# A decoder layer on eight cores: a reordered front, from the load queue to the selection rounds

## What was changed

The SyncE queue is reordered. Blocks 4 to 7 are loaded last of the first stretch; blocks 14 and 15 go to the slots of `ada_side` that blocks 4 and 5 leave, and blocks 0 to 3 to `ada_raw` behind the pairs 8 to 15; `ada_product` takes the blocks in the order 4 to 15, 0 to 3. GpSimd makes the low halves 0 to 2 after the index scores, VectorE makes 3 to 7, between turns of the selection. TensorE computes the last `w_a` block by output tile, index and misc tiles first, with the index products between the key tiles. Products of own queries, values and keys change places. Gate sums 18 to 23 move: 18 and 19 among and after the index scores, 20 to 23 behind the masked scores. The diff, with the slot functions and the constant `ADA_BLOCKS = 16` left out:

```diff
@@ -409,57 +409,54 @@
             ada_load(15)
             wa_load(6)
             wa_load(7)
-            for kb in range(WV_SLOTS):
-                wv_load(kb)
             ada_load(16)
+            ada_load(17)
+            wv_load(0)
             wqo_load(0)
-            for n in range(17, 20):
+            wv_load(1)
+            ada_load(18)
+            wv_load(2)
+            wqo_load(1)
+            ada_load(19)
+            wqo_load(2)
+            for n in range(20, 23):
                 ada_load(n)
-            wqo_load(1)
-            wqo_load(2)
-            for n in range(20, ADA_DVE):
-                ada_load(n)
+            wv_load(3)
+            wqo_load(3)
+            wv_load(4)
+            wqo_load(4)
+            wqo_load(5)
             wout_load(0)
-            sp.wait_ge(S("a_done"), KB)
-            block_load(4)
-            wv_load(3)
-            block_load(5)
-            wv_load(4)
+            wv_load(5)
             wout_load(1)
-            wqo_load(3)
-            wout_load(2)
-            wqo_load(4)
-            block_load(6)
-            wqo_load(5)
-            sp.wait_ge(S("ada_used"), ADA_DVE)
-            block_load(0)
-            wv_load(5)
-            wout_load(3)
             wqo_load(6)
-            block_load(7)
+            ada_load(23)
             wv_load(6)
             wqo_load(7)
-            block_load(1)
             wv_load(7)
-            block_load(2)
-            block_load(3)
+            wout_load(2)
+            wout_load(3)
+            for m in range(4, 8):
+                block_load(m)
 
             sp.wait_ge(S("v_done"), NT)
             block_pair(8)
             block_pair(10)
+            block_pair(12)
+            for m in (14, 15):
+                sp.wait_ge(S("ada_mm"), m - 13)
+                block_load(m)
+            for m in range(4):
+                sp.wait_ge(S("ada_used"), ADA_G1 + 5 + m)
+                block_load(m)
             sp.dma_start(wq[:, 0, :, :], wq_in[0]).then_inc(S("xq_in0"), 16)
-            block_pair(12)
-            sp.wait_ge(S("ada_mm"), 1)
-            block_load(14)
-            sp.wait_ge(S("ada_mm"), 2)
-            block_load(15)
             for side in range(2):
                 sp.dma_start(keys[64 * side:64 * side + 64, :, :], keys_in[side]).then_inc(S("keys_in"), 16)
 
             sp.wait_ge(S("k_ready"), M_HEADS)
             sp.dma_start(x_own[:, :, :], x_in[:, :, OWN0:]).then_inc(S("x_own_in"), 16)
             for p in range(1, PAIRS):
-                sp.wait_ge(S("ada_mm"), ADA_RING + SIDE_SLOTS + 2 * p)
+                sp.wait_ge(S("ada_mm"), SIDE_SLOTS + 2 * p)
                 sp.dma_start(wq[:, p, :, :], wq_in[p]).then_inc(S(f"xq_in{p}"), 16)
 
             def wg2_load(k):
@@ -528,19 +520,13 @@
                         own.did(ins)
                 ins.then_inc(S("conv_q"), 1)
 
-            pool.wait_ge(S("h_low"), KB)
-            value_low(0)
-            value_low(1)
-            value_low(2)
-            conv_keys(0)
-            value_low(3)
-            conv_keys(1)
-            value_low(4)
-            conv_keys(2)
-            value_low(5)
-            conv_keys(3)
-            value_low(6)
-            value_low(7)
+            pool.wait_ge(S("idx_added"), PAIRS)
+            for kb in range(WV_SLOTS):
+                pool.wait_ge(S("wv_high"), kb + 1)
+                pool.tensor_tensor(wv_lo[:, kb, :], wv_raw[:, kb, :], wv_hi[:, kb, :].bitcast(fp32), ALU.subtract
+                                   ).then_inc(S("wv_low"), 1)
+            for c in range(M_HEADS):
+                conv_keys(c)
             conv_queries()
 
             pool.wait_ge(S("decay_exp"), 1)
@@ -642,21 +628,28 @@
 
             act.wait_ge(S("qa_done"), 1)
             A(qa_tok[:, :], bank[0][:, :], ACT.Copy).then_inc(S("tok_out"), 1)
-            for kb in range(WV_SLOTS):
-                value_high(kb)
-            act.wait_ge(S("a_done"), KB)
+            value_high(0)
+            act.wait_ge(S("qa_done"), 2)
+            A(ia[:, :], bank[1][:, :], ACT.Identity, bias=cols[:, C_IA:C_IA + 1]).then_inc(S("a_out"), 1)
+            act.wait_ge(S("qa_done"), 3)
             A(zmisc[:, :], bank[6][:, :], ACT.Identity, bias=cols[:, C_MISC:C_MISC + 1]).then_inc(S("a_out"), 1)
-            A(ia[:, :], bank[1][:, :], ACT.Identity, bias=cols[:, C_IA:C_IA + 1]).then_inc(S("a_out"), 1)
 
             def keys_out(c):
                 A(zk[:, c, :], k_bank[c][:, :], ACT.Identity, bias=cols[:, C_MK + c:C_MK + c + 1]).then_inc(S("zk_ready"), 1)
 
+            value_high(1)
             act.wait_ge(S("misc_tr"), 1)
             A(misc[:, :, :], bank[6][:, :].rearrange("p (j e) -> p j e", j=NT), ACT.Copy).then_inc(S("misc"), 1)
-            for p in range(PAIRS):
-                idx_relu(p)
-                keys_out(p)
-            act.wait_ge(S("a_out"), 1)
+            value_high(2)
+            idx_relu(0)
+            idx_relu(1)
+            act.wait_ge(S("qa_done"), 4)
+            keys_out(0)
+            idx_relu(2)
+            idx_relu(3)
+            act.wait_ge(S("a_done"), KB)
+            for c in range(1, M_HEADS):
+                keys_out(c)
             conv_taps(0)
             own.did(A(rows[:, ROW_W, :], zmisc[MI:MI + 4, :], ACT.Copy))
             own.did(A(rows[:, ROW_L, :], zmisc[MF:MF + 4, :], ACT.Copy))
@@ -665,28 +658,28 @@
             value_high(3)
             own.do(A(rows[:, ROW_MX, :], rows[:, ROW_MX, :], ACT.Exp, scale=-1.0))
             A(rows[:, ROW_MX, :], rows[:, ROW_MX, :], ACT.Ln, bias=1.0).then_inc(S("soft_f"), 1)
+            value_high(4)
             conv_taps(1)
-            value_high(4)
             conv_silu(0)
             conv_taps(2)
             value_high(5)
             conv_silu(1)
+            value_high(6)
             conv_taps(3)
-            value_high(6)
             conv_silu(2)
             conv_silu(3)
             value_high(7)
             act.wait_ge(S("qo_done"), KB)
             A(mo_tok[:, :], mo_bank[:, 0:2 * P], ACT.Copy).then_inc(S("tok_out"), 1)
+            act.wait_ge(S("col_tr"), 1)
+            A(wcol[:, :, :], gate_bank[:, 0:16].rearrange("p (j h) -> p j h", j=NT), ACT.Copy).then_inc(S("wcol"), 1)
+            A(emm[:, :], gate_bank[0:OWN, 16:20], ACT.Copy).then_inc(S("wcol"), 1)
             act.wait_ge(S("tok_tr"), 2)
             for c in range(M_HEADS):
                 ins = A(mo[:, c, :], mo_turned(c), ACT.Sigmoid, bias=cols[:, C_MO + c:C_MO + c + 1])
                 ins.then_inc(S("mo_ready"), 1)
             act.wait_ge(S("conv_q"), 1)
             A(qc[:, :, :], qtap[:, 0, :, :], ACT.Silu).then_inc(S("q_ready"), 1)
-            act.wait_ge(S("col_tr"), 1)
-            A(wcol[:, :, :], gate_bank[:, 0:16].rearrange("p (j h) -> p j h", j=NT), ACT.Copy).then_inc(S("wcol"), 1)
-            A(emm[:, :], gate_bank[0:OWN, 16:20], ACT.Copy).then_inc(S("wcol"), 1)
             for j in range(NT):
                 act.wait_ge(S("v_done"), j + 1)
                 A(v_aug[:, j, :, 0:M_DH], mv_bank[j][:, :].rearrange("p (h d) -> p h d", h=M_HEADS), ACT.Copy
@@ -894,12 +887,11 @@
 
 
             ada_sum(16)
+            ada_sum(17)
             dve.wait_ge(S("tok_tr"), 1)
             V.tensor_tensor(qa[:, :, :], bank[0][:, :].rearrange("p (h t) -> p h t", h=A_HEADS),
                             cols[:, C_QA:C_QA + A_HEADS].unsqueeze(2).broadcast_to([P, A_HEADS, OWN]), ALU.add
                             ).then_inc(S("qa_ready"), 1)
-            for n in range(17, 20):
-                ada_sum(n)
 
             dve.wait_ge(S("misc"), 1)
             for half in range(2):
@@ -916,7 +908,10 @@
                     ins = V.scalar_tensor_tensor(out=score[:, :], in0=relu[:, p % 2, :], scalar=w, in1=score[:, :],
                                                  op0=ALU.mult, op1=ALU.add)
                 ins.then_inc(S("idx_added"), 1)
-
+                if p == 1:
+                    ada_sum(18)
+
+            ada_sum(19)
             dve.wait_ge(S("zk_ready"), M_HEADS)
             edge = lambda a: a.rearrange("p (n t) -> p n t", t=OWN)[:, 0:T // OWN - 1, OWN - CONV_W:]
             for c in range(M_HEADS):
@@ -942,8 +935,17 @@
                         dve.wait_ge(rnd, 2 * r + 2)
                     dve.sem_clear(rnd)
 
-            best_keys(2)
-
+            def value_low(kb):
+
+                dve.wait_ge(S("wv_high"), kb + 1)
+                V.tensor_tensor(wv_lo[:, kb % WV_SLOTS, :], wv_raw[:, kb % WV_SLOTS, :],
+                                wv_hi[:, kb % WV_SLOTS, :].bitcast(fp32), ALU.subtract).then_inc(S("wv_low"), 1)
+
+            best_keys(1)
+            dve.wait_ge(S("wv_low"), WV_SLOTS)
+            value_low(3)
+            best_keys(1)
+            value_low(4)
 
             dve.wait_ge(S("soft_f"), 1)
             own.do(V.scalar_tensor_tensor(out=R(ROW_L), in0=R(ROW_L), scalar=0.0, in1=R(ROW_MX), op0=ALU.min,
@@ -957,7 +959,8 @@
                                         op1=ALU.max))
```

(90 more changed lines are left out.)

## The program it belongs to

```python
ada = silu(c) @ w_ada + b_ada
sh1, sc1, g1, sh2, sc2, g2 = split(ada, 6)
h = rmsnorm(x, norm1_g) * (1 + sc1) + sh1
mq, mk, mv, mo, mi, mf, aq, ak, av, iq, ik, iw = split_cols(h @ w_in + b_in)
mq, mk = silu(causal_conv([mq, mk], conv_qk))          # 4 taps
hm = headnorm(mlstm(mq, mk, mv, mi, mf)) * sigmoid(mo)  # 4 heads
score = sum_h iw * relu(iq @ ik.T)                      # indexer, then the top 128 causal keys of a query
ha = headnorm(attention(aq, ak, av, over the top 128))
x = x + g1 * ([hm, ha] @ w_out)
h2 = rmsnorm(x, norm2_g) * (1 + sc2) + sh2
# peer: per token 8 heads, top 16 of 128 x 128 experts, each a 1024-wide u and v row
x = x + g2 * sum(gate * gelu(h2 . u[e]) * v[e])
return rmsnorm(x, final_g)
```

## Baseline

| | us |
|---|---|
| time before, median of 3 runs | 394.95 (394.52 to 398.98) |
| the profiled execution | 394.85 |
| its span, slowest core | 393.1 |
| TensorE busy | 281.8 (72%) |
| VectorE busy | 235.8 (60%) |
| ScalarE busy | 147.5 (38%) |
| GpSimd busy | 108.9 (28%) |
| chain that ended last: DMA, PE, DVE | 43%, 32%, 14% of the span |
| traffic | 117.82 MB, mean 300 GB/s |

### Profiler output for the unedited kernel

How to read it: one execution, slowest core, us unless ns; L and a number is a source line. 1 busy time by engine, 2 the same in 40 slices (tenths; PEclk the granted TensorE clock), 3 DMA queues, 4 the chain that set the end, 5 groups by cost and what they waited for, 6 DMA issues and landing times.

```text
span 393.1 us, 4533 instructions; the slowest of 8 cores (380.4 to 393.1 us)
## 1 busy us (share of the span) xinstructions
PE 281.8 (72%) x1531; PEld 173.0 (44%) x1531; DVE 235.8 (60%) x554; ACT 147.5 (38%) x370; POOL 108.9 (28%) x109
## 2 busy tenths in 40 slices
PE   5888999983998999999524686628746165666653
PEld 1655666552776767588413233215222042222222
DVE  2689894799959323378578343793446943433353
ACT  2433234649437352123625232342233342222234
POOL 2000001254845000015641724307342063231000
PEclk9999999995799689999975859859975585555576
DMA  7999999999980997997999999999999999999991
GB/s 198 348 339 325 327 307 296 339 330 342 328 264 8 239 297 168 300 358 247 281 342 327 344 336 317 334 336 336 336 330 332 336 323 332 324 332 329 332 316 53
DMA packets 22491, 117.82 MB, mean 300 GB/s; under 512 B 3522, under 2 KB 3522, under 8 KB 12994
## 3 DMA queue, kind: packets, MB, share of 16 engines
q0 software_dynamic: 9504, 67.11, 51.3%
q1 hardware_dynamic: 12818, 50.35, 40.5%
q10 hardware_dynamic: 146, 0.07, 0.1%
HBM read 117.26 MB, written 0.26 MB: 299 GB/s over the span
## 4 chain that ended last, share of the span: by engine, by line
DMA 43%; PE 32%; DVE 14%; issue 4%; ACT 3%; POOL 3%; POOLq 0%; SPq 0%; DVEq 0%; ACTq 0%
DMA ring<-in_experts,expert 18%; DMA ring<-in_experts,half_row 8%; DMA ring_more<-in_experts,expert 8%; DMA wqo_raw<-in_w_qo 4%; PE bank L1560 4%; PE bank L1217 3%; PE bank L1219 3%; PE bank L1218 3%; DMA wa_raw<-in_w_a 3%; POOL ring L565 2%; PE bank L1415 2%; DMA x<-in_x 2%; PE bank L1402 2%; PE bank L1291 2%; PE bank L1386 2%
## 5 line engine op out<-in xcount | busy, mean ns | idle before, releaser
L1560 PE MATMUL bank<-ring,diag 128*64 128x256 f32 x352 | 64.0, 494 | 55.3 <-ACT diag L795 53.3
L1186 DVE CUSTOM_DVE_ANT_0 dot_junk<-ring,h_tok 128x1024 f32<-128x1024 f32 x44 | 53.3, 1224 | 59.3 <-DMA ring<-in_experts,expert 57.5
L565 POOL DMA_INDIRECT ring<-in_experts,expert x42 | 47.9, 1141 | 111.3 <-PE bank L1560 59.6
L1560 PEld LDWEIGHTS bank<-ring,diag 128*64 128x64 f32 x352 | 32.8, 173 | 89.9 <-issue 87.0
L1560 PE MATMUL bank<-ring_more,diag 128*64 128x256 f32 x160 | 35.2, 570 | 30.3 <-ACT diag L795 30.3
L791 ACT ACTIVATE gelu<-dots 128x1 f32<-128x1 f32 x64 | 12.8, 201 | 97.4 <-DVE dots L1186 97.3
L1186 DVE CUSTOM_DVE_ANT_0 dot_junk<-ring_more,h_tok 128x1024 f32<-128x1024 f32 x20 | 24.3, 1224 | 30.7 <-DMA ring_more<-in_experts,expert 30.4
L1560 PEld LDWEIGHTS bank<-ring_more,diag 128*64 128x64 f32 x160 | 16.5, 197 | 49.3 <-issue 48.3
L565 POOL DMA_INDIRECT ring_more<-in_experts,expert x20 | 21.6, 1078 | 35.2 <-PE bank L1560 33.3
L504 POOL TENSOR_TENSOR wv_lo<-wv_raw,wv_hi 128x512 fp32r<-128x512 f32 x8 | 11.0, 1382 | 69.8 <-ACT wv_hi L613 69.8
L795 ACT ACTIVATE diag<-half_sum,coef 128x64 f32<-128x64 f32 x64 | 22.2, 348 | 8.8 <-PE bank L1560 6.8
(11 more groups left out here) (290 smaller groups left out, 514.7 us busy)
## 6 DMA issues: line engine op xcount, KB each, us to landing
ada_raw<-in_ada SPq DMA_DIRECT2D x18, 512.0 KB, 14.2
wa_raw<-in_w_a SPq DMA_DIRECT2D x8, 896.0 KB, 10.3
ada_early<-in_ada SPq DMA_DIRECT2D x12, 512.0 KB, 13.6
wqo_raw<-in_w_qo SPq DMA_DIRECT2D x8, 512.0 KB, 14.9
wout<-in_wout SPq DMA_DIRECT2D x4, 1024.0 KB, 18.0
wq<-in_wq SPq DMA_DIRECT2D x4, 1024.0 KB, 10.3
wg<-in_g SPq DMA_DIRECT2D x4, 1024.0 KB
ada_wide<-in_ada SPq DMA_DIRECT2D x3, 1024.0 KB, 11.4
```

The lines of the kernel that those rows point to most:

```text
L565: pool.indirect_dma_start(out=ring_slot(n), out_offset=None, in_=experts, in_offset=bass.IndirectOffsetOnAxis(ap=expert[:, pair, k:k + 1], ...
L1186: V.tensor_tensor_reduce(out=dot_junk[:, n % 2, :], in0=ring_slot(n)[:, 0:D], in1=h2_tok[:, :], scale=1.0, scalar=0.0, op0=ALU.mult, op1=A ...
L1560: ins = mm(y_bank[k][below(half), 0:D // 4], diag[:, n % 2, :], v[:, c], start=(n == 0), stop=(n == SLOTS - 1))
```

## Expected

It took the front chain, limited by VectorE's selection rounds, to set when the DMA-filling gathers start. Gains of 3.9, about 5 and at most 1 us, less 3.2, summed to 6 us: 389.0 us, between 384.5 and 394.5.

## Timing with the edit

Faster: a run takes 0.93% less time than it did.

The change made the kernel 0.93% faster: 389.93 us median (387.34 to 393.05, 14 runs) against 393.62 us (392.37 to 401.38, 14 runs), ratio 0.9907, 95% interval 0.9877 to 0.9937. The profiled execution took 392.18 us, with a span of 390.4 us on its slowest core, core 7.

What follows compares the result with a forecast made beforehand.

Steps and rivals of the forecast that it cites:

- Loads are not the limit there, the selection rounds on VectorE are.: Front, where DMA was almost idle from 118 to 128 us (8 GB/s): VectorE's selection rounds, not loads, set the pace.
- The wait ahead of the query sum: VectorE's 3.90 us idle ahead of zq, from a 17.08 us wait for wqo_raw; new load order removes it: 3.9 us.
- Gate sums and index tiles ahead of the first maximum: Three 1.23 us gate sums leave the stretch before the first maximum, index tiles come over 1 us sooner: about 5 us.
- Five value halves: Added on VectorE between the selection rounds, each estimated at 0.65 us: a cost of 3.2 us together.
- At most 1 us net from the key products and the two sums moved ahead of the decay products: 7.02 us of key products start before the second logits; query convolution and two sums (2.5 us) limit the gain.
- The end moves with the start of the gathers: Closing gather stream keeps DMA full from about 170 us (316 to 358 GB/s), so its start, set by the front, moves the end.
- The other side: Last blocks load behind late gate sums, wq, keys, x_own queue behind; some 10 us come back, about 399 us or more.

## Looking back

### Why the prediction was right, and where it was not

Forecast: 389.0 us from 394.95, a gain of 6 us. Measured: 3.7 us (389.93 against 393.62, ratio 0.9907), and 4.8 us on another chip (384.61 against 389.43). The direction was right, the sum was too large, and one of its premises was wrong. That 389.93 lies so near to 389.0 is in part luck: over 14 runs the kernel before came out 1.3 us below the median of its first three.

**The main cause is the load queue, and it pays only together with the shorter chain on VectorE.** With the old order of the second half of the queue alone put back, the kernel took 389.67 us against 389.25 before, ratio 1.001, where the unaltered change stands at 0.987 to 0.991: all of the gain is lost. With the last four gate sums alone put back ahead of the selection, and the load of one of them with it, the kernel took 388.73 us, ratio 0.999: the gain is lost as well. Before, the fourth tile of `w_qo` came late, behind output weights and gate blocks that were needed much later. The prediction called the 17.08 us of its load a wait, but they are the time from issue to landing; TensorE waited 6.1 to 10.6 us for it on the eight cores before, and at most 2.0 us for any tile after. TensorE worked through the own queries and the values behind it, so everything that needs the last of them was late: VectorE's query sum and the last value product. The loads of the next stretch wait for that value product, and the DMA engines stood almost idle until then: 24 GB/s at 120 to 130 us on one core before, 282 after. They resumed at 127.1 us (median of the cores) before and at 119.2 after.

**"Loads are not the limit there, the selection rounds on VectorE are."** This premise was wrong, although the next sentence of the prediction counted the very wait that refutes it. With the old order of that half of the queue and the value halves back on GpSimd, but with the moved sums, tiles and products as changed, VectorE waited 3.9 to 9.0 us for the query products on the eight cores and the kernel took 390.15 us, ratio 1.002. Without the load order, the earlier selection is worth nothing.

**The wait ahead of the query sum, counted as 3.9 us.** It went, from a median of 3.5 us to 0.65. But it is not a term that can be priced by itself: with the selection earlier it would have grown. Putting the load order back cost 5.1 us (389.67 against 384.61, on two chips), and 8.4 us without value halves on VectorE (390.15 against 381.73, on one chip). The two chains are parallel, VectorE's and that of the loads, and both had to be shortened.

**Gate sums and index tiles ahead of the first maximum, counted as 5 us.** Measured 3.4 (median start 86.0 to 82.6). The index scores ended 0.75 us earlier, and the stretch from there to the first maximum went from 7.2 to 4.75 us, 2.4 us less, where three sums of 1.23 us had left it. What the sum left out stands in the same stretch, the four small masks of the keys' edges. VectorE on core 5 before:

```profile
78.37 0.47 DVE L923 TENSOR_TENSOR zk<-zk,valid 128x28 f32<-128x28 f32 x4
```

and after, with GpSimd at the same time:

```profile
76.08 2.62 DVE L918 TENSOR_TENSOR zk<-zk,valid 128x28 f32<-128x28 f32 x4
```

```profile
75.09 4.74 POOL L526 TENSOR_TENSOR wv_lo<-wv_raw,wv_hi 128x512 fp32r<-128x512 f32 x3 [71.24 <-DVE score L908]
```

They took 2.2 to 2.6 us on every core instead of 0.5, and on every core GpSimd was at the three value halves that the change has put there. So moving those three halves behind the index scores seems to have a price of about 2 us ahead of the selection that the prediction put at nothing. It also held the load queue, which waited 15.8 us at one go on core 5 until the first of them was done. That the halves cause the longer masks is inferred from the overlap; no run moved them alone. The loss with the four sums put back is in part of the same kind: they took 7.4 us there instead of 4.9. For the index tiles ahead of the key tiles, counted as over 1 us, no effect on the time is shown: with them put back the kernel took 385.13 us, ratio 0.989. On the slowest core the new queue also cost something: a high half waited 1.48 us for its load ahead of the first relu.

**Five value halves at an estimated 0.65 us, 3.2 us in all.** On core 5 three of them came near to that, at 0.69 to 0.79 us. The two that are made in one go behind the gate rows took 2.97 us on core 5, where GpSimd was at key convolutions until 105.44 us, and 1.29 us on core 4, where it was idle:

```profile
103.01 2.97 DVE L941 TENSOR_TENSOR wv_lo<-wv_raw,wv_hi 128x512 fp32r<-128x512 f32 x2 [0.15 <-DVE rows L960]
```

```profile
105.28 1.29 DVE L941 TENSOR_TENSOR wv_lo<-wv_raw,wv_hi 128x512 fp32r<-128x512 f32 x2 [0.15 <-DVE rows L960]
```

All five took 3.5 to 6.1 us on the eight cores, median 4.9. The kernel with all five back on GpSimd took 381.73 us against 384.61: they cost 2.9 us, and no gain from them shows. They are one reason why a change that removes two waits brings so little. GpSimd needs 1.27 us for one, in gaps between its convolutions. The Trainium skill, "GPSIMD Engine Reference", section "4.1 Engine selection", gives VectorE for elementwise work on a tile because GpSimd is about twice as slow at two-input operations. The durations agree, 0.69 against 1.27 us; the time of the kernel went the other way, because VectorE's chain set it and GpSimd's did not.

**At most 1 us net from the key products and the two sums moved ahead of the decay products.** That was about right: behind the decay arguments nothing was gained (first gather 47.9 us behind them before and after, by the medians). The 7.02 us of the products before were those of core 5; on four of the eight cores they took 3.8. Moving the two sums further back, behind the fourth masked scores, did not help the kernel (387.16 us, ratio 0.994): on three cores the decay products then started at 125.3 to 125.7 us, on the other five only at 128.1 to 129.5. On those five the 32 key products, which stand ahead of the logits that VectorE waited for, took 4.8 to 6.3 us, on the three 3.7 to 3.8; 6.25 us went with a granted clock of 0.60 in that stretch, 3.76 us with 1.00. The Trainium skill, "TensorE: Matmul & The Clock Gate", section "What's actually happening", describes a gate that lets pass half or all of the pulses of a 2.4 GHz clock. The durations agree with a share of the stretch at each of the two levels, 1.2 and 2.4 GHz, and on the five cores the sums were not what ended last.

**The end moves with the start of the gathers.** It does, first gather 3.7 us earlier and the time 3.7 us shorter, but the bytes are the better measure. With the four sums put back ahead of the selection the gathers began at the same 167.4 us as with the unaltered change, and yet the profiled execution took 2.1 us longer (388.65 against 386.55, on two chips); it had moved 0.8 MB less by 190 us.

**The other side**, last blocks and `wq` arriving too late for the projection, about 399 us, did not come: the views of waits after list no wait for a load between 130 and 172 us, on any of the eight cores.

**Not tried apart:** the first half of the new load order with blocks 0 to 3 late, the new order of TensorE's products, and the place of GpSimd's three value halves.

### What to carry to other kernels

When the chain shows a wait for a load, ask what else stands behind that product before you book the wait as one term: here it held back a query sum on VectorE and the release of the next loads, and part of it hid behind VectorE's own work. Two parallel chains of nearly equal length must both be shortened; undo each alone to see it. Each then seems to be worth the whole gain, as here with ratios of 1.001 and 0.999. And work moved off a slow engine onto the one that sets the chain is a cost, however fast that engine does it: 0.69 us in the chain is more than 1.27 us beside it. When work moves on one engine, look also at what the other engines do in its new place.

### What the runs showed of the hardware

- A core ends the earlier the more it has moved by 190 us, some 20 us into the gathers. From 190 us on DMA moved about 0.33 MB per us in all profiles. Over the 72 cores of the nine profiles the span fell by 2.8 us for each MB moved by then (the two are correlated at 0.92 over all, and at 0.93 to 0.98 within a profile). As the bytes of a run are fixed, this is a measure of the lead and not its cause. Among the profiled executions, against the unaltered change (56.5 MB, 386.55 us), the old load order had moved 1.5 MB less and took 2.9 us longer; with the value halves on GpSimd it was 1.1 MB more and 3.9 us less; with the gate sums behind the fourth masked scores 0.2 MB more and 0.8 us less. The Trainium skill, "DMA: Bandwidth & Descriptors", section "Issuing engines are not separate DMA queues", says that transfers of all issuing engines end up on the same 16 DMA engines and interleave. The profile fits this: queue 0 of the gathers and queue 1 of the loads together held 91.5% of the 16 engines' span.
- Some VectorE instructions took longer while GpSimd was at two-input work. Three of the four gate sums put back ahead of the first maximum took 2.03 to 2.30 us instead of 1.22, on every core, while GpSimd was at value halves and key convolutions; the one that began in a gap of GpSimd's took 1.22. Four masks of 128x28 took 2.2 to 2.6 us beside GpSimd's value halves and 0.47 us without, and two value halves 2.97 us beside key convolutions and 1.29 without. The cause was not tried apart.
- The same kernel before took 393.6 us on one chip and 389.2 to 389.4 on two others, a difference larger than the 3.7 us gained on the first. So the ratios to the kernel before are the firm comparison, and differences of times, starts and MB between two chips are not as sure.
